# Rotary halves of a retention layer exchanged by on-chip transfers instead of a permutation product

**Profiler page.** One profiled execution on the slowest core, in us unless ns is written; L12 is line 12 of the kernel. 1 busy time (PEld: TensorE's weight loads), 2 busy tenths in 40 slices (PEclk: granted clock), 3 DMA queues, 4 the chain that ended last, 5 costly groups with the idle time before them and its releaser, 6 DMA issues.

```text
span 2703.8 us, 47577 instructions
## 1 busy us (share of the span) xinstructions
PE 2614.0 (97%) x16458; PEld 2039.2 (75%) x16458; DVE 1473.7 (55%) x2059; ACT 634.4 (23%) x1159; POOL 1487.6 (55%) x945
## 2 busy tenths in 40 slices
PE   7889999999999999999999999999999999999999
PEld 5676888877776677787888887766677777888887
DVE  6776747364556637774342424556647774443434
ACT  2333000023324423541200002234423431200002
POOL 4565565655544444446666666643544456666665
PEclk9999999999999999999999999999999999999999
DMA  4212333323211122223323233311122223333332
GB/s 150 67 44 86 93 93 93 93 87 104 86 56 49 41 88 63 67 74 90 94 93 95 92 98 109 94 49 48 48 85 60 69 72 100 91 95 95 94 95 93
DMA packets 72725, 222.67 MB, mean 82 GB/s; under 512 B 9344, under 2 KB 12544, under 8 KB 72576
## 3 DMA queue, kind: packets, MB, share of 16 engines
q1 hardware_dynamic: 72576, 220.63, 26.7%
HBM read 218.50 MB, written 2.10 MB: 82 GB/s over the span
## 4 chain that ended last, share of the span: by engine, by line
PE 87%; DVE 5%; DVEq 2%; issue 2%; DMA 1%; POOL 1%; ACT 1%; POOLq 1%; ACTq 0%; SPq 0%
PE acc L475 77%; PE bank L475 10%; DMA raw<-in_w_pg 1%; DVEq L1527 1%; POOL w_lo L354 1%; PE bank L1047 0%; DVE rw_bon L1085 0%; DVEq L1617 0%; DVE z_rw L1085 0%; DVE rw_SCB L1085 0%; DMA x<-in_x 0%; DVE xg_lo L1167 0%; DVE rw_AR L1615 0%; DVE rw_AR L1085 0%; DVE rw_Dl L1085 0%
## 5 line engine op out<-in xcount | busy, mean ns | idle before, releaser
L354 POOL TENSOR_TENSOR w_lo<-raw,w_hi 128x1024 fp32r<-128x1024 f32 (+3 forms) x438 | 966.1, 2206 | 304.4 <-PE acc L475 281.2
L347 POOL TENSOR_SCALAR w_hi<-raw 128x1024 fp32r<-128x1024 f32 (+3 forms) x438 | 430.7, 983 | 714.0 <-PE acc L475 606.0
L475 PE MATMUL acc<-xg_hi,w_hi 128*128 128x512 f32 x2224 | 595.8, 405 | 36.7 <-issue 16.4
L475 PE MATMUL acc<-xg_lo,w_hi 128*128 128x512 f32 x2224 | 590.4, 401 | 0.0
L475 PE MATMUL acc<-xg_hi,w_lo 128*128 128x512 f32 x2224 | 587.7, 399 | 0.0
L475 PEld LDWEIGHTS acc<-xg_hi,w_hi 128*128 128x128 f32 x2224 | 413.1, 189 | 154.7 <-issue 61.5
L475 PEld LDWEIGHTS acc<-xg_lo,w_hi 128*128 128x128 f32 x2224 | 418.2, 189 | 105.6 <-issue 6.1
L475 PEld LDWEIGHTS acc<-xg_hi,w_lo 128*128 128x128 f32 x2224 | 416.6, 188 | 101.1 <-issue 0.3
L1894 ACT ACTIVATE ffn_act<-ffn_t 128x512 f32<-128x512 f32 x100 | 63.3, 633 | 778.4 <-DVEq L1145 619.5
L1085 DVE TENSOR_TENSOR x<-x,acc 128x512 f32<-128x512 f32 x104 | 71.3, 688 | 316.1 <-PE acc L475 315.4
L475 PE MATMUL acc<-hid_hi,w_hi 128*128 128x512 f32 x656 | 182.9, 397 | 3.7 <-POOL w_lo L354 1.6
(11 more groups left out here) (342 smaller groups left out, 2838.4 us busy)
## 6 DMA issues: line engine op xcount, KB each, us to landing
raw<-in_w_up SPq DMA_DIRECT2D x132, 512.0 KB, 3.6
raw<-in_w_down SPq DMA_DIRECT2D x48, 512.0 KB, 3.6
raw<-in_w_gate SPq DMA_DIRECT2D x48, 512.0 KB, 3.6
raw<-in_w_ret SPq DMA_DIRECT2D x32, 512.0 KB, 3.6
raw<-in_w_rw SPq DMA_DIRECT2D x28, 512.0 KB, 3.6
raw<-in_w_o SPq DMA_DIRECT2D x48, 256.0 KB, 2.6
raw<-in_w_in SPq DMA_DIRECT2D x18, 512.0 KB, 3.6
raw<-in_w_down SPq DMA_DIRECT2D x24, 384.0 KB, 2.9
```

Source lines behind the costliest of these rows:

```text
L347: nc.gpsimd.tensor_scalar(w_hi[:, s, 0:n], raw[:, s, 0:n], 1.0, 0.0, ALU.mult, ALU.add).then_inc(w_half[s], 1)
L354: nc.gpsimd.tensor_tensor(w_lo[:, s, 0:n], raw[:, s, 0:n], bits(w_hi[:, s, 0:n]), ALU.subtract).then_inc(w_split[s], 1)
L475: return nc.tensor.matmul(o, a, b, start=first, stop=last, skip_group_check=shared)
```

**Starting point.**

| | before |
|---|---|
| measured time, median of 3 (lowest to highest) | 2705.15 us (2704.61 to 2706.4) |
| span of the profiled execution | 2703.8 us |
| TensorE matmul busy | 2614.0 us, 97% |
| TensorE weight load busy | 2039.2 us, 75% |
| VectorE busy | 1473.7 us, 55% |
| GpSimd busy | 1487.6 us, 55% |
| ScalarE busy | 634.4 us, 23% |
| chain that ended last, TensorE's share | 87% |
| chain that ended last, VectorE / its queue / DMA | 5% / 2% / 1% |

**Task.**

```python
def _rotary(x, pos):                       # x: (B, T, heads, 64)
    ...
    cos, sin = jnp.cos(ang)[:, None, :], jnp.sin(ang)[:, None, :]
    x1, x2 = x[..., :half], x[..., half:]
    return jnp.concatenate([x1 * cos - x2 * sin, x2 * cos + x1 * sin], axis=-1)

def retention(q, k, v, gate):
    ...
    qh = _rotary(q.reshape(B, T, H, d).astype(jnp.float32), pos)
    kh = _rotary(k.reshape(B, T, H, d).astype(jnp.float32), pos) * (d ** -0.5)
    ...
    s = jnp.einsum('bnihd,bnjhd->bnhij', qc, kc) * dmat
    inner = jnp.einsum('bnhij,bnjhe->bnihe', s, vc)
    kv = jnp.einsum('bnjhd,bnjhe,hj->nbhde', kc, vc, zeta)
    ...
    o = _rms((inner + cross).reshape(B, T, H, d)).reshape(B, T, RET_WIDTH)
    o = o * jax.nn.silu(gate.astype(jnp.float32))
```

**Change tried.** The matrix `swap` and TensorE's `rotate` go. ScalarE's queue instead starts four transfers for each tile, each of 32 partitions x 8 chunks x 128 tokens (rows of 512 bytes, 128 KB), which write the exchanged rows of queries and keys from `z_rt` into a new buffer `turned` in SBUF. It lies over `ffn_sq` and `ffn_h`, which are not in use in this stage, and the four small buffers change their order for that. The transfers of tile 0 are started once retention's data and constants are there, those of tile n + 1 after `rot` of tile n. VectorE waits for all four and reads `turned` where it read the banks.

```diff
--- before.py
+++ after.py
@@ -58,8 +58,6 @@
     c["ones"] = np.ones((P, P))
     c["eps"] = np.tile(np.array([EPS, LN_EPS]), (P, 1))
     half = HD // 2
-    swap = np.where(i % HD < half, i + half, i - half)
-    c["swap"] = (swap[:, None] == i[None, :]) * 1.0
     inv = (1.0 / (np.float32(10000.0) ** (np.arange(half, dtype=np.float32) * np.float32(2.0) / np.float32(HD)))).astype(np.float32)
     ang = (np.arange(T, dtype=np.float32)[None, :] * inv[i % half][:, None]).astype(np.float32)
     c["cos"] = np.cos(ang)
@@ -101,7 +99,7 @@
 
 RWKV = [("w2", (4, P)), ("a2", (4, P)), ("g2", (4, P)), ("rwmask", (2 * CH,)), ("lev", (6, CH)),
         ("ident64", (CH,)), ("reset64", (T,))]
-RETAT = [("swap", (P,)), ("cos", (T,)), ("sin", (T,)), ("xi", (4, P)), ("dmat", (2, 4, P)), ("zeta", (8,)), ("cdecay", (4,)),
+RETAT = [("cos", (T,)), ("sin", (T,)), ("xi", (4, P)), ("dmat", (2, 4, P)), ("zeta", (8,)), ("cdecay", (4,)),
          ("atmask", (NT, 2 * P))]
 
 
@@ -194,8 +192,9 @@
         at[0] = scratch
         mixed, _ = place("mixed", (DC, T))
         ffn = {}
-        for name in ("sq", "t", "act", "h"):
+        for name in ("t", "act", "sq", "h"):
             ffn[name], h_at = place("ffn_" + name, (T,))
+        turned, _ = place("rt_turned", (8, P), offset=h_at - 4 * T)
         mixer = at[0]
         for name, shape in (("pad", (2, T + 2)), ("cv", (2, T))):
             ffn[name], _ = place("ffn_" + name, shape)
@@ -961,12 +960,6 @@
                     pe.wait_ge(sems[name], (l * NT + n) * per + k)
                     pe.sem_inc(pe_turn, 1)
 
-                def rotate(n):
-
-                    after(s3, "rev", n)
-                    mm(bank[0][:], K["swap"][:], tile_of(z_rt, 0, 4, n), True, True)
-                    mm(bank[1][:], K["swap"][:], tile_of(z_rt, 4, 4, n), True, True).then_inc(s3["sw"], 1)
-
                 def values(n):
 
                     if n == 0:
@@ -986,7 +979,6 @@
                                       an["k"][r, j // 2, n * P:(n + 2) * P], True, True)
                     last.then_inc(s4["sc"], 1)
 
-                rotate(0)
                 for n in range(NT):
                     F = O + 2 * n
                     if n == 0:
@@ -1024,7 +1016,6 @@
                     after(s3, "osb", n)
                     head_sums(bank[4][:], rt["sq"][:].rearrange("p a b -> p (a b)")).then_inc(s3["osum"], 1)
                     if n < NT - 1:
-                        rotate(n + 1)
                         values(n + 1)
                     else:
                         after(s3, "rev", NT)
@@ -1765,13 +1756,13 @@
                     ns = slice(n * P, (n + 1) * P)
                     cosn, sinn = mid(K["cos"][:, ns], 4), mid(K["sin"][:, ns], 4)
                     tt(rt["t1"][:], tile_of(z_rt, 0, 4, n), cosn)
-                    after(s3, "sw", n)
-                    tt(rt["t2"][:], r3(bank[0][:], 4), sinn)
+                    dve.wait_ge(s3["sw"], (l * NT + n) * 64 + 64)
+                    tt(rt["t2"][:], turned[:, 0:4, :], sinn)
                     dve.drain()
                     tt(rt["qr"][:], rt["t1"][:], rt["t2"][:], ALU.add)
                     dve.drain()
                     tt(rt["t1"][:], tile_of(z_rt, 4, 4, n), cosn)
-                    tt(rt["t2"][:], r3(bank[1][:], 4), sinn)
+                    tt(rt["t2"][:], turned[:, 4:8, :], sinn)
                     tt(rt["qx"][:], rt["qr"][:], K["xi"][:])
                     dve.drain()
                     tt(rt["kr"][:], rt["t1"][:], rt["t2"][:], ALU.add)
@@ -2226,6 +2217,13 @@
                     act.wait_ge(sems[name], (l * NT + n) * per + k)
                     act.sem_inc(act_turn, 1)
 
+                def turn(n):
+
+                    for g in range(4):
+                        to, frm = slice(g * HD // 2, (g + 1) * HD // 2), slice((g ^ 1) * HD // 2, ((g ^ 1) + 1) * HD // 2)
+                        act.dma_start(turned[to, :, :], tile_of(z_rt, 0, 8, n)[frm, :, :]).then_inc(s3["sw"], 16)
+
+                turn(0)
                 for n in range(NT):
                     after(s3, "vT", n)
                     fn(rt["vt"][:], bank[5][:], ACT.Copy).then_inc(s3["vt"], 1)
@@ -2234,6 +2232,9 @@
                     fn(rt["gs"][:], tile_of(z_rt, 8, 4, n), ACT.Silu).then_inc(s3["silu"], 1)
                     table(SIGMOID)
                     gate_sigmoid(2 * n)
+                    if n < NT - 1:
+                        after(s3, "rot", n)
+                        turn(n + 1)
                     table(LOG_EXP)
                     after(s3, "osum", n)
                     rsqrt(rt["sq"][:], r3(bank[4][:], 4), HD, 0).then_inc(s3["root"], 1)
```

**Estimate beforehand.** TensorE was taken as the bound, with VectorE's rotation in its chain only at tile 0. 8 us lost less 5.2 saved gave 2.8 per layer, 5.7 in two, plus a little for SBUF reads: 2711.5 us, range 2702 to 2723.

**After the run.** Slower: a run takes 1.3% more time than it did.

| | before | after |
|---|---|---|
| measured time, median of 4 (lowest to highest) | 2705.41 us (2704.61 to 2706.4) | 2739.72 us (2738.13 to 2741.21) |
| ratio, 95% interval | | 1.0129 (1.0115 to 1.0143) |
| span of the profiled execution | 2703.8 us | 2739.4 us |
| TensorE matmul busy | 2614.0 us | 2617.4 us |
| VectorE busy | 1473.7 us | 1481.6 us |

The change costs 34.3 us. TensorE has 32 matmul instructions less (16426 against 16458) and is still busy 3.4 us longer.

What follows compares the result with a forecast made beforehand.

Steps and rivals of the forecast that it cites:

- 8 us lost at tile 0: Tile 0 of each layer: transfers land at 1024 to 1024.5, so the scores, at 1021.02 before, slip about 8 us.
- removed TensorE work shortens tiles 1 to 3: Tiles 1 to 3: three rotations of about 1.72 us per layer leave TensorE's gapless chain, saving 5.2 us; transfers stay hidden.
- behind the copy and the table load: Tile 0, ScalarE's program: copy ends at 1017.1, table load takes 1.28 us, so the first issue is near 1018.4.
- strongest way to the other side: Tile 0: overlapping issues, landing about 4 us after the first; slip 5 us or less, about 2704 us; chance of faster 0.10.
- the 1.6 that were estimated: Tile 0, ScalarE's queue: four transfer issues, estimated at 0.4 us each.
- the 512 KB load that the forecast took: Tile 0 transfers: landing takes 3.6 us, as for another 512 KB, or a little more for 512-byte rows.
- VectorE's 4.5 us from the landing to the scores: Tile 0: VectorE finishes 4.5 us behind the landing of the exchanged rows, at about 1028.8.
- the size of the removed work: Tiles 1 to 3: a rotation's four passes take about 1.72 us; three rotations per layer make 5.2 us.
- warning of a missed margin in later tiles: Later tiles: a missed margin was named as a way to be worse than forecast, without a size.

**Why the prediction was wrong.**

The prediction said 2711.5 us, 2702 to 2723, slower; the kernel took 2739.72 us, 34.3 us more than before, where 6 us more were forecast. That the direction came out right is luck. The forecast added up two terms per layer, 8 us lost at tile 0 and 5.2 us saved in tiles 1 to 3. The first measured 4.3 us, and with that its own sum would have been 0.9 us gained per layer, about 2703 to 2704 us. What made the kernel slower are two things that the sum put at nothing: waits in tiles 1 to 3, and TensorE's lower clock behind each pause.

**Main cause.** In tiles 1, 2 and 3 of both layers TensorE waits 3.44 us for VectorE. Without the rotation TensorE and GpSimd's splits of the weights come 1.7 us earlier, so that a GpSimd subtraction now falls beside a VectorE product, which takes 2.83 us instead of 0.69. With that subtraction cut short the kernel took 2707.26 us: these waits and the lower clock behind them are 32.5 us. The pause at tile 0 costs 10.9 us in two layers, and the removed products give back 8.9 us; 32.5 + 10.9 - 8.9 is 34.5 us, the measured loss within 0.2 us.

**Step that failed: removed TensorE work shortens tiles 1 to 3, 5.2 us per layer.** It was argued from a chain in which TensorE never waited, and VectorE's chain beside it was taken as early enough. What TensorE's chain did not show is how close VectorE ran. Each slot of weight products on TensorE is summed in one of two accumulators in PSUM, and VectorE has to read the old sum before the next slot may start there. Before, `mixed`, the product of VectorE that frees accumulator 1 for the slot behind the scores, ended at 1046.60, and that slot's turn in the chain of waits came at 1047.27. The hand-over takes 0.1 us (after the change `mixed` ends at 1057.98 and the slot starts at 1058.08), so the margin was about 0.6 us; by the timeline, where TensorE's pieces overlap and the slot's first pass begins at 1047.03, it was 0.3. These are the lines of VectorE and of GpSimd in the kernel before, in tile 1:

```profile
1034.21 0.69 DVE L1085 TENSOR_TENSOR ffn_t<-acc,rstd 128x512 f32<-128x512 f32 x1 [2.20 <-PE acc L475]
...
1042.49 0.69 DVE L1085 TENSOR_TENSOR rt_o<-rt_o,rt_sq 128x512 f32<-128x512 f32 x1
1043.26 0.69 DVE L1085 TENSOR_TENSOR rt_o<-rt_o,rt_gs 128x512 f32<-128x512 f32 x1
...
1045.92 0.68 DVE L1085 TENSOR_TENSOR mixed<-acc,ffn_act 128x512 f32<-128x512 f32 x1
```

```profile
1045.85 2.41 POOL L354 TENSOR_TENSOR w_lo<-raw,w_hi 128x1024 fp32r<-128x1024 f32 x1 [0.89 <-PE acc L475]
```

And the same place in the changed kernel, first VectorE, then GpSimd:

```profile
1043.31 0.69 DVE L1076 TENSOR_TENSOR ffn_t<-acc,rstd 128x512 f32<-128x512 f32 x1 [2.56 <-PE acc L474]
...
1051.87 1.33 DVE L1076 TENSOR_TENSOR rt_o<-rt_o,rt_sq 128x512 f32<-128x512 f32 x1
1053.28 2.83 DVE L1076 TENSOR_TENSOR rt_o<-rt_o,rt_gs 128x512 f32<-128x512 f32 x1
...
1057.30 0.68 DVE L1076 TENSOR_TENSOR mixed<-acc,ffn_act 128x512 f32<-128x512 f32 x1
```

```profile
1051.28 1.39 POOL L346 TENSOR_SCALAR w_hi<-raw 128x1024 fp32r<-128x1024 f32 x1 [2.05 <-PE acc L474]
1053.22 2.35 POOL L353 TENSOR_TENSOR w_lo<-raw,w_hi 128x1024 fp32r<-128x1024 f32 x1 [0.55 <-PE acc L474]
```

GpSimd's splits of the weights follow TensorE. Counted from VectorE's gate product `ffn_t` at the head of its chain (1034.21 before, 1043.31 after), the long subtraction began 11.6 us behind it before the change and 9.9 us behind it after: 1.7 us earlier. Before, the long subtraction (2.41 us) began just as VectorE was at `mixed`, which reads PSUM and took its usual 0.68 us. After, it began 0.06 us ahead of a product of two tiles in SBUF, and that product took 2.83 us instead of 0.69. From the gate product to `mixed` it took 11.7 us before and 14.0 after: 2.3 us more, about the 2.1 us of that one product. VectorE's other products in this stretch gained and lost time as well, since GpSimd's work met some of them before the change too, but these differences nearly cancel. TensorE asked for the accumulator 1.7 us sooner. Together, less the margin (2.3 + 1.7 - 0.6), that is the wait of 3.44 us, here in tile 1; the other five tiles have the same wait and the same product of 2.83 us.

The Trainium skill, SBUF — State Buffer, section "SBUF: two separate sides", says that VectorE and GpSimd share one pair of SBUF ports as an exclusive lock, which a VectorE operation with two SBUF inputs and a GpSimd operation that reads SBUF cannot hold at once, so that the later one blocks. By that rule the product waits for the subtraction's end and then runs, 2.35 + 0.69 us less the 0.06 us between the starts, an estimate of about 3.0 us by the trace's durations; the trace's 2.83 us agrees within 0.2 us.

Runs show this too. With the swap products put back as idle work in tiles 1 to 3, the transfers and VectorE's reads from SBUF kept, the waits vanished and the kernel took 2720.53 us, 19.2 us less with more work. With GpSimd's subtraction cut to 32 columns in these tiles the same product took 0.69 us, the waits vanished and the kernel took 2707.26 us; the same cut in the kernel before gave 2705.24 us against 2705.67 us, nothing. So the main cause of the loss is that VectorE's chain, held up by GpSimd, frees TensorE's accumulator too late once TensorE comes earlier. Moving the releasing product ahead of the held one did not help (2753.1 us), since TensorE then waited 3.65 us for `kz`, the next thing that it needs from VectorE.

**Step that was left out: what a pause does to TensorE's clock.** The forecast mentioned no clock. The granted clock of the changed kernel in the stretches around tile 0's pause, behind the wait of tile 1 and around the wait of tile 2 (from and to, length, busy time and count of each engine, clock as a share of 2.4 GHz, DMA share, GB/s):

```profile
1021.50:1028.10 6.60, 0.23 (x3) 0.00 (x0) 4.13 (x6) 2.40 (x3) 2.34 (x1) 0.81 0.46 130
1028.10:1031.00 2.90, 2.87 (x21) 2.67 (x21) 0.69 (x1) 0.63 (x1) 0.00 (x0) 0.50 0.18 47
...
1035.00:1054.00 19.00, 19.00 (x112) 15.07 (x111) 13.41 (x16) 5.74 (x8) 9.24 (x7) 1.00 0.18 56
...
1058.00:1064.00 6.00, 5.77 (x41) 4.64 (x42) 4.97 (x7) 3.83 (x4) 1.89 (x2) 1.00 0.49 144
1081.50:1084.90 3.40, 0.00 (x0) 0.00 (x0) 3.18 (x4) 0.00 (x0) 0.92 (x1) 0.82 0.33 69
1084.90:1090.40 5.50, 5.47 (x14) 4.35 (x14) 3.27 (x6) 3.83 (x4) 0.62 (x1) 0.50 0.52 151
```

Behind tile 0's pause and behind the wait of tile 2 TensorE ran at a clock of 0.50, 1.2 instead of 2.4 GHz. The scores, transposes and slot behind tile 0's pause took 2.08, 1.04 and 3.40 us instead of 1.16, 0.59 and 2.81: 2.0 us more. In tiles 2 and 3 the slot took 5.46 and 4.59 us instead of 2.81: 2.7 and 1.8 us more. In tile 1 of the first layer the same wait cost almost nothing (3.05 us at a clock of 1.00), in tile 1 of the second 2.7 us. Over both layers the pieces behind pauses are 14.9 us longer, which is more than the 13.8 us of the eight rotations that are gone and the main reason why TensorE is busier than before with 32 instructions less.

**Step that was over-sized: tile 0.** The forecast let ScalarE start the transfers behind the copy and the table load, let them land 3.6 us or more after the last issue, and had the scores slip by 8 us. They slipped by 4.3 us, so what the forecast had called its strongest way to the other side, a slip of 5 us or less, is what happened at tile 0. The first issue came ahead of both the copy and the table load (1019.13 against 1019.45 and 1020.05), 2 us sooner than reckoned once the later start of the stage is taken off. Four issues took 2.7 us in all, more than the 1.6 that were estimated, but the last 128 KB, in rows of 512 bytes, landed 2.4 us after its issue, nearer to the 64 KB load of `swap` before (1.9 us) than to the 512 KB load that the forecast took (3.6 us). VectorE's 4.5 us from the landing to the scores was right (1023.60 to 1028.13). With tile 0 alone rotated by TensorE's product again the kernel took 2724.11 us, 15.6 us less. With GpSimd's subtraction cut short in both kernels, so that neither has the waits in tiles 1 to 3, the same step made 10.9 us (2707.26 against 2696.38 us): 5.4 us per layer, the lower clock included. Why it is worth 4.7 us more beside the waits stays open.

**Step that held: the size of the removed work.** The forecast priced the six rotations of tiles 1 to 3 at 10.4 us. With tile 0 rotated by the product and GpSimd's subtraction cut short, the kernel took 2696.38 us, against 2705.24 us for the kernel before with the same short subtraction: 8.9 us. The forecast's warning of a missed margin in later tiles named the place but gave it no price; it was the larger part of the result.

**What to carry to other kernels.**

Work taken off a saturated engine can move the work of the engines that follow it. Before counting it as saved, read in the timeline the margin of each hand-over that the engine needs next (here 0.3 to 0.6 us), and which operations of VectorE with two sources in SBUF would then lie beside GpSimd's. And a new pause on TensorE is priced with the slower passes that can stand behind it (here 0.2 to 2.7 us for a slot), from the granted clock of the stretch that follows.

**What was not expected of the hardware.**

- Work that nobody reads made the kernel 19.2 us faster (2720.53 against 2739.72 us), by shifting GpSimd's long subtraction off the VectorE product that it had held up.
- ScalarE's queue issued a transfer at 1019.13 us, before an activation and a table load that stand ahead of it in ScalarE's program (they ran at 1019.45 and 1020.05).
- A VectorE product of 0.69 us took 2.83 us in three tiles of each layer beside a GpSimd subtraction of 2.35 us, and the product `mixed`, which reads PSUM, kept its 0.68 us beside one of 2.41 us.
